# Up-projection tile pairs as seven block products instead of eight, with partial sums read from PSUM in mid accumulation

## The edit

Group 0 stays as it was. The other 20 pairs are computed as a 2x2 block product in the form of Strassen that Winograd gave: the contraction is cut in two halves of 512 and the positions in two halves of 528, and a value tile with its gate tile gives the other 2x2. Seven products (A11, S2, S1, S3, A12, A22, S4) replace eight. The positions of a half go in two matmuls of 264 columns, so a pair takes 7 x 4 x 3 x 2 = 168 matmuls of 264 columns in place of 144 of 352. The sums of activation blocks (t1 to t4) are made once, between group 0 and the first pair; the sums of weight blocks are made by GpSimd for each pair, with a rounding and a subtraction for each of seven 128x512 units, in a ring of five units. Six banks hold a pair; ScalarE and VectorE read a bank after its first product while the group stays open, and TensorE adds the next product into it after that. The activation buffer holds one group, the residual is scaled later, and two groups instead of three share the closing sums.

```diff
@@ -59,24 +59,36 @@
 
 FF = 5632 // P // 4
 NSLOT = 3
-TAIL = 3
-
-
-def ffn_panels():
-
-    order = [("u", 0, i) for i in range(4)]
-    for j in range(1, FF - TAIL + 1):
-        order += [("u", j, 0), ("u", j, 1), ("d", j - 1, 0), ("u", j, 2), ("u", j, 3), ("d", j - 1, 1)]
-    order += [("u", j, i) for j in range(FF - TAIL + 1, FF) for i in range(4)]
-    return order + [("d", j, s) for j in range(FF - TAIL, FF) for s in range(2)]
-
-
-PANEL = {key: P_FFN + q for q, key in enumerate(ffn_panels())}
-N_PANEL = P_FFN + len(PANEL)
+NUNIT = 5
+HN = T // 2
+QN = HN // 2
+KH = KT // 2
+HALF = KH * P
+PARTS = ("A11", "S1", "S2", "S3", "A12", "A22", "S4")
+
+
+def ffn_items():
+
+    order = [("u", 0, i) for i in (0, 2, 1, 3)] + [("p", 1, 0), ("d", 0, 0), ("d", 0, 1)]
+    for j in range(1, FF - 2):
+        order += [("p", j, 1), ("p", j + 1, 0), ("d", j, 0), ("d", j, 1)]
+    order += [("p", FF - 2, 1), ("p", FF - 1, 0), ("p", FF - 1, 1)]
+    return order + [("d", j, s) for j in (FF - 2, FF - 1) for s in range(2)]
+
+
+ITEMS = ffn_items()
+PANEL, N_PANEL = {}, P_FFN
+for item in ITEMS:
+    PANEL[item] = N_PANEL
+    N_PANEL += 2 if item[0] == "p" else 1
 WO_PANELS = range(P_OUT + 2, P_OUT + KT)
-TAIL_PANELS = range(N_PANEL - 2 * TAIL + NSLOT, N_PANEL)
-RING = [p for p in range(N_PANEL) if p not in WO_PANELS and p not in TAIL_PANELS]
+RING = [p for p in range(P_FFN + 4) if p not in WO_PANELS]
 SLOT = {p: r % NSLOT for r, p in enumerate(RING)}
+
+UNITS = [(item, part) for item in ITEMS[4:] for part in (PARTS if item[0] == "p" else (0, 1))]
+UNIT_READY = {unit: P_FFN + 4 + r + 1 for r, unit in enumerate(UNITS)}
+UNIT_RING = [unit for unit in UNITS if unit[0][0] == "p" or unit[0][1] < FF - 1]
+UNIT_SLOT = {unit: (2 + r) % NUNIT for r, unit in enumerate(UNIT_RING)}
...
-            order += [("u", j, i, n) for i in (2 * h, 2 * h + 1) for n in range(NT)]
-            if j <= FF - TAIL:
-                order += [("d", j - 1, m, n) for m in range(4 * h, 4 * h + 4) for n in range(NT)]
+    order += [("u", 0, i, n) for i in (2, 1) for n in (0, 1)]
+    order += [("u", 0, i, 2) for i in (0, 2, 1)] + [("u", 0, 3, n) for n in range(NT)]
+    for item in ITEMS[4:]:
+        if item[0] == "p":
+            order += [(b, 2 * item[1] + item[2], q) for b in "xyv" for q in range(2)]
+        elif item[1] < FF - 2:
+            order += [("d", item[1], m, n) for m in range(4 * item[2], 4 * item[2] + 4) for n in range(NT)]
...
+            def round_unit(unit, to, src):
+                count = UNIT_READY[unit]
+                nc.gpsimd.tensor_copy(to[:, 0, :], src).then_inc(w_hi, 1)
+                pool.wait_ge(w_hi, count)
+                nc.gpsimd.tensor_tensor(to[:, 1, :], src, to[:, 0, :].bitcast(F32), ALU.subtract).then_inc(w_ready, 1)
+                pool.wait_ge(w_ready, count)
+
+            def block_unit(unit, src):
+                unit_free(unit)
+                round_unit(unit, wu[:, UNIT_SLOT[unit], :, :], src)
+
+            def sum_unit(out, a, b, op, count):
+                nc.gpsimd.tensor_tensor(out, a, b, op).then_inc(w_sum, 1)
+                pool.wait_ge(w_sum, count)
+
+            def pair_part(item, part):
+                p, sums = PANEL[item], 4 * (2 * item[1] + item[2] - 2)
+                a1, a2 = raw[:, p % 2, 0:HALF], raw[:, p % 2, HALF:D]
+                g1, g2 = raw[:, (p + 1) % 2, 0:HALF], raw[:, (p + 1) % 2, HALF:D]
+                if part == "A11":
+                    pool.wait_ge(raw_in[p % 2], (p // 2 + 1) * 16)
+                    block_unit((item, part), a1)
+                elif part == "S1":
+                    pool.wait_ge(raw_in[(p + 1) % 2], ((p + 1) // 2 + 1) * 16)
+                    if sums == 0:
+                        pool.wait_ge(*ready(("u", 0, 1, NT - 1)))
+                    sum_unit(tmp[:, :], g1, g2, ALU.add, sums + 1)
+                    block_unit((item, part), tmp[:, :])
+                elif part == "S2":
+                    sum_unit(tmp[:, :], tmp[:, :], a1, ALU.subtract, sums + 2)
+                    block_unit((item, part), tmp[:, :])
+                elif part == "S3":
+                    sum_unit(g1, a1, g1, ALU.subtract, sums + 3)
+                    block_unit((item, part), g1)
+                elif part == "A12":
+                    block_unit((item, part), a2)
+                elif part == "A22":
+                    block_unit((item, part), g2)
+                else:
+                    sum_unit(tmp[:, :], a2, tmp[:, :], ALU.subtract, sums + 4)
+                    pool.sem_inc(raw_used, 2)
+                    block_unit((item, part), tmp[:, :])
...
+            def sums_low(kt):
+                h1, h2 = ((hb[:, 0, :], hb[:, 1, :]), (ST[:, 0, 0:T], ST[:, 1, 0:T]))[kt % 2]
+                pool.wait_ge(ts_hi, kt + 1)
+                nc.gpsimd.tensor_tensor(tb[:, 1, 1, kt, :], h1[:, HN:T], tb[:, 1, 0, kt, :].bitcast(F32), ALU.subtract)
+                nc.gpsimd.tensor_tensor(tb[:, 2, 1, kt, :], h2[:, 0:HN], tb[:, 2, 0, kt, :].bitcast(F32), ALU.subtract).then_inc(t34_lo, 1)
+
             for p in range(2, P_FFN + 2):
                 split(p)
             for n in range(NT):
@@ -429,8 +555,21 @@
                     h2_low(n, k)
                 if n == 0:
                     split(P_FFN + 2)
-            for p in range(P_FFN + 3, N_PANEL):
-                split(p)
+            split(P_FFN + 3)
+            sums_low(0)
+            sums_low(1)
+            pair_part(ITEMS[4], "A11")
+            sums_low(2)
+            pair_part(ITEMS[4], "S1")
+            sums_low(3)
+            for part in PARTS[2:]:
+                pair_part(ITEMS[4], part)
...
+            def term(pi, part, to, q, x, start):
+
+                w = wu[:, UNIT_SLOT[("p", pi // 2, pi % 2), part], :, :]
+                if q == 0:
+                    pe.wait_ge(w_ready, UNIT_READY[("p", pi // 2, pi % 2), part])
+                for k in range(KH):
+                    for i, (wi, xi) in enumerate(((0, 0), (0, 1), (1, 0))):
+                        last = mm(to, w[:, wi, k * P:(k + 1) * P], x[:, xi, k, q * QN:(q + 1) * QN],
+                                  start=(start and k == 0 and i == 0), stop=(k == KH - 1 and i == 2), skip_group_check=True)
+                return last
+
+            def up_pair(pi):
+                b11, b21, b22, t1 = XA[:, :, 0:KH, 0:HN], XA[:, :, KH:KT, 0:HN], XA[:, :, KH:KT, HN:T], XA[:, :, 0:KH, HN:T]
+                t2, t3, t4 = (tb[:, i, :, :, :] for i in range(3))
+                for q in range(2):
+                    term(pi, "A11", fill(("x", pi, q)), q, b11, True).then_inc(term_rdy, 1)
+                if pi == 2:
+                    pe.wait_ge(ts_lo, KH)
+                for q in range(2):
+                    term(pi, "S2", fill(("y", pi, q)), q, t2, True).then_inc(term_rdy, 1)
+                if pi == 2:
+                    pe.wait_ge(ts_lo, KH + 2)
+                for q in range(2):
+                    term(pi, "S1", fill(("v", pi, q)), q, t1, True).then_inc(term_rdy, 1)
+                if pi == 2:
+                    pe.wait_ge(t34_lo, KH)
+                for q in range(2):
+                    pe.wait_ge(part_rd, part_of("U2", pi, q))
+                    term(pi, "S3", bank(("y", pi, q)), q, t3, False).then_inc(term_rdy, 1)
+                for q in range(2):
+                    pe.wait_ge(s1_rd, seen(pi, q))
+                    term(pi, "A12", bank(("x", pi, q)), q, b21, False).then_inc(ready(("x", pi, q))[0], 1)
+                for q in range(2):
+                    pe.wait_ge(part_rd, part_of("U3", pi, q))
+                    term(pi, "A22", bank(("y", pi, q)), q, t4, False).then_inc(ready(("y", pi, q))[0], 1)
+                for q in range(2):
+                    pe.wait_ge(part_rd, part_of("C22", pi, q))
+                    term(pi, "S4", bank(("v", pi, q)), q, b22, False).then_inc(ready(("v", pi, q))[0], 1)
...
             open_banks = []
-            for j in range(FG - TAIL, FG - 1):
-                for m in range(KT):
-                    if j == FG - TAIL:
-                        open_banks.append(fill(("t", m, 0)))
-                    down_last(open_banks[m], m, 0, (j,))
             for m in range(KT):
-                down_last(open_banks[m], m, 0, range(FG - 1, FG))
+                open_banks.append(fill(("t", m, 0)))
+                down_last(open_banks[m], m, 0, (FF - 2,))
+            for m in range(KT):
+                down_last(open_banks[m], m, 0, (FF - 1,))
             for n in range(1, NT):
                 for m in range(KT):
-                    down_last(fill(("t", m, n)), m, n, range(FG - TAIL, FG))
+                    down_last(fill(("t", m, n)), m, n, (FF - 2, FF - 1))
...
+            def first_take(pi):
+                row_open(pi, 1)
+                for q in range(2):
+                    act.wait_ge(term_rdy, term_of("A11", pi, q))
+                    A(ub1[:, 2 + q * QN:2 + (q + 1) * QN], bank(("x", pi, q)), ACT.Copy).then_inc(s1_rd, 1)
+
+            def x_take(pi):
```

(307 more changed lines are left out.)

256 lines of the change are left out of this document (138 added, 118 removed).

## What the kernel has to compute

```python
D_MODEL, SEQ, DEC_SEQ, D_FF, CONV_W = 1024, 1024, 32, 2816, 3

def conv_ffn(h, conv_buf, w_up, b_up, conv_w, conv_b, w_down):
    T = h.shape[1]
    u = h @ w_up + b_up                       # 1056 positions in all x 1024 -> x 5632
    ctx = jnp.concatenate([conv_buf.astype(u.dtype), u], axis=1)
    uc = conv_b + sum(conv_w[j] * ctx[:, j:j + T] for j in range(CONV_W))
    a, g = jnp.split(uc, 2, axis=-1)
    return (a * jax.nn.gelu(g)) @ w_down, ctx[:, T:]

def trunk_layer(...):
    ...   # adaLN, windowed attention, mLSTM, projections, first LayerNorm: not touched
    h = x * (1 + sc2) + sh2
    f, conv_new = conv_ffn(h, conv_buf, prm['w_up'], prm['b_up'], prm['conv_w'], prm['conv_b'], prm['w_down'])
    x = layer_norm(ALPHA * x + g2 * f, prm['ln2_w'], prm['ln2_b'])
```

## Baseline

| | us |
|---|---|
| median of 3 runs | 1876.46 (1876.03 to 1879.82) |
| span of the profiled execution | 1878.7 |
| TensorE matmul busy | 1842.8 (98%) |
| VectorE busy | 997.5 (53%) |
| ScalarE busy | 599.2 (32%) |
| GpSimd busy | 543.8 (29%) |

### One profiled run, no edit

One profiled execution on the slowest core, in us unless ns is written; L12 is line 12 of the kernel. 1 busy time (PEld: TensorE's weight loads), 2 busy tenths in 40 slices (PEclk: granted clock), 3 DMA queues, 4 the chain that ended last, 5 costly groups with the idle time before them and its releaser, 6 DMA issues.

```text
span 1878.7 us, 28973 instructions
## 1 busy us (share of the span) xinstructions
PE 1842.8 (98%) x11799; PEld 1771.6 (94%) x11799; DVE 997.5 (53%) x1779; ACT 599.2 (32%) x1289; POOL 543.8 (29%) x306
## 2 busy tenths in 40 slices
PE   8999999999999999999999999999999999999996
PEld 6999888888999999899999999999999999999996
DVE  4837875674332234264345768436446545544477
ACT  3213444533222233243121563222222222222335
POOL 0432212212222222233336344333333323323320
PEclk9999999999999999999999999999999999999998
DMA  9543321113333344265343002111111111111102
GB/s 390 170 143 110 114 92 71 56 60 109 124 110 108 121 125 119 80 212 204 104 142 123 12 1 68 45 45 46 45 45 47 53 48 46 46 45 45 46 33 85
DMA packets 78749, 173.29 MB, mean 92 GB/s; under 512 B 9156, under 2 KB 42308, under 8 KB 78488
## 3 DMA queue, kind: packets, MB, share of 16 engines
q1 hardware_dynamic: 55112, 119.63, 19.6%
q10 hardware_dynamic: 23504, 51.80, 7.8%
HBM read 139.18 MB, written 32.24 MB: 91 GB/s over the span
## 4 chain that ended last, share of the span: by engine, by line
PE 93%; DVE 3%; DMA 1%; ACT 1%; DVEq 1%; issue 1%; ACTq 0%; POOL 0%; SPq 0%; POOLq 0%
PE acc L448 38%; PE px L718 17%; PE acc L718 10%; PE px L728 8%; PE acc L728 5%; PE px L695 2%; PE px L519 1%; PE acc L695 1%; PE px L548 1%; PE px L531 1%; PE px L545 1%; PE px L621 1%; PE px L620 1%; PE px L619 1%; PE px L533 1%; PE acc L757 1%
## 5 line engine op out<-in xcount | busy, mean ns | idle before, releaser
L448 PE MATMUL acc<-x_hilo_a,w_hilo 128*128 128x352 f32 x4032 | 664.4, 324 | 2.3 <-ACT x_c L839 1.7
L448 PEld LDWEIGHTS acc<-x_hilo_a,w_hilo 128*128 128x128 f32 x4032 | 643.0, 188 | 10.6 <-issue 9.9
L408 POOL CAST w_hilo<-w_raw 128x1024 fp32r<-128x1024 f32 x130 | 145.7, 1121 | 1173.9 <-PE acc L448 625.1
L410 POOL TENSOR_TENSOR w_hilo<-w_raw,w_hilo 128x1024 fp32r<-128x1024 f32 x130 | 334.6, 2574 | 10.4
L718 PE MATMUL px<-x_hilo_a,w_hilo 128*128 128x352 f32 x1968 | 319.7, 323 | 0.0
L718 PEld LDWEIGHTS px<-x_hilo_a,w_hilo 128*128 128x128 f32 x1968 | 315.9, 189 | 0.5 <-issue 0.5
L718 PE MATMUL acc<-x_hilo_a,w_hilo 128*128 128x352 f32 x1200 | 194.2, 321 | 0.0
L718 PEld LDWEIGHTS acc<-x_hilo_a,w_hilo 128*128 128x128 f32 x1200 | 191.4, 188 | 0.0
L728 PE MATMUL px<-ffn_act,w_hilo 128*128 128x352 f32 x864 | 145.2, 322 | 0.0
L728 PEld LDWEIGHTS px<-ffn_act,w_hilo 128*128 128x128 f32 x864 | 139.1, 188 | 0.2
L1457 DVE SCALAR_TENSOR_TENSOR c_state<-c_state,stage,px 128x257 f32<-128x257 f32 x36 | 17.3, 482 | 207.2 <-PE px L621 207.2
(11 more groups left out here) (247 smaller groups left out, 2187.4 us busy)
## 6 DMA issues: line engine op xcount, KB each, us to landing
w_raw<-in_w_panels SPq DMA_DIRECT2D x141, 512.0 KB, 3.5
z_spill<-stage ACTq DMA_DIRECT2D x41, 528.0 KB, 2.7
adaT_ring<-in_w_adaT SPq DMA_DIRECT2D x32, 512.0 KB, 4.6
stage<-z_spill ACTq DMA_DIRECT2D x20, 528.0 KB, 5.3
ada_ring<-in_w_ada SPq DMA_DIRECT2D x16, 512.0 KB, 13.7
zc<-z_spill SPq DMA_DIRECT2D x8, 1024.0 KB, 9.7
x_c<-in_x SPq DMA_DIRECT2D x8, 528.0 KB, 15.2
x_c<-in_x ACTq DMA_DIRECT2D x8, 528.0 KB, 3.9
```

Of the source, the lines that this page charges most:

```text
L408: nc.gpsimd.tensor_copy(to[:, 0, :], raw[:, s, :]).then_inc(w_hi, 1)
L410: nc.gpsimd.tensor_tensor(to[:, 1, :], raw[:, s, :], to[:, 0, :].bitcast(F32), ALU.subtract).then_inc(w_ready, 1)
L448: last = mm(acc[:, n, 0:NW], whl[:, slot, wi, k * P:(k + 1) * P], rhs[:, xi, k, n * NW:(n + 1) * NW], start=(k == 0 and j == 0), stop=(k = ...
```

## On the chip

| | before | after |
|---|---|---|
| median, us | 1877.39 (1876.03 to 1879.82) | 1895.15 (1894.27 to 1895.79) |
| span of the profiled execution, us | 1878.7 | 1894.0 |
| TensorE matmul busy, us | 1842.8 | 1808.4 |
| GpSimd busy, us | 543.8 | 897.0 |
| VectorE busy, us | 997.5 | 1115.0 |

The account below looks back on a forecast made before the run. The prediction took TensorE to bound the part that changes. Its terms were 1876.5 - 47 + 25 + 9 + 3 = 1866 us; it predicted 1865 us, range 1840 to 1885.

Parts of the forecast that it names:

- The gain: In the 20 pairs: 168 matmuls of 122.3 ns replace 144 of 159.0 ns per pair, removing 47 us.
- The rival for slower: In the pairs: weight load or late partial sums make a matmul 135 ns; about 1,909 us; chance of slower 0.20.
- The transition: Between group 0 and the first pair: idle TensorE of 13 us plus stalls of 4, 4 and some 4: 25 us.
- The wait: After group 0: its second tile's last bank is taken only after the fourth round of sums, TensorE idle 13 us.
- The three later stalls: After the first idle time: t1, first partial sums and late scaling of the residual add 4, 4 and some 4 us.
- The tail: At the end: 6 us more waiting for the last group and 3 us for VectorE's closing work.
- Its step for the closing LayerNorm: At the end: VectorE, busy 41.4 of 54 us, gets the same closing work against fewer matmuls, 3 us more.
- small waits for partial sums in the 20 pairs: In the 20 pairs: TensorE waits briefly for partial sums, 3 us in all.

Follow-up runs that it names:

- the constant alone: The kernel before with TAIL = 2 in place of 3, so two groups share the closing sums, no block products: 1892.65 us, ratio 1.008.

## Review

### Why the prediction was wrong

The forecast was 1865 us (its terms add up to 1866.5), 12 us faster; measured were 1895.15 us, 18 us slower. The main cause: costs that come once, at the start and at the end of the series of pairs, are larger than what 20 pairs save. The saving is 47 to 49 us. Leaving out only the making of the activation sums brought the kernel to 1865.17 us, 30.0 us less and 12.8 us under the kernel before. Giving the old kernel nothing but two groups in place of three in its closing sums made it 14.7 us slower. These two parts are 44.7 us of some 65 that are lost.

**The gain was right.** The prediction took a matmul of 264 columns as its columns at 2.4 GHz and the 12.3 ns that came on top of 352, together 122.3 ns. The trace has 121.7 ns, a period of two pairs and a down-projection went from 68.7 to 64.0 us, and neither the weight load nor GpSimd nor a partial sum holds TensorE up from the second pair to the one before the last. The rival for slower, 135 ns a matmul, did not come about; the kernel was slower all the same, by the other side of the sum. The Trainium skill (TensorE: Matmul & The Clock Gate, "Back-to-back issue gap") says that the spacing in a stream of load and matmul pairs is set by both. In this profile the spacing still follows the matmul alone at 264 columns of fp32r: 352 less 264 columns are 36.7 ns at 2.4 GHz, and the spacing fell by 37.3 ns.

**The transition was mis-sized: 25 us in the prediction, 37.4 measured.** The wait was the right one and in the right place: the first bank of the first pair, held by a row of group 0 that ScalarE takes only after the activation sums. It was put at 13 us and is 22.0 us. The step that failed is the end of the chain. The last sum was ready at 1156.1 us, near the 1155 us at which the prediction had the bank taken. But ScalarE must then make the first convolution row (until 1157.6 us), and VectorE must work off that row (until 1161.3 us), before the one row buffer is free and the bank can be taken; TensorE starts 5.9 us after the last sum. The other 3 us are that group 0 ended 2.1 us earlier than it was put, and the sums 1.1 us later. GpSimd, VectorE and ScalarE in the changed kernel:

```profile
1154.76 1.30 POOL L549 TENSOR_TENSOR h_sums<-stage,h_sums 128x528 fp32r<-128x528 f32 x1
1156.02 1.27 POOL L502 TENSOR_TENSOR w_sum<-w_sum,w_raw 128x512 f32<-128x512 f32 x1
1156.15 0.20 ACT L1353 ACTIVATE conv_out<-stage 128x2 f32<-128x2 f32 x1 [4.23 <-POOL h_sums L549]
...
1156.35 1.26 ACT L1359 ACTIVATE stage<-stage,ffn_consts_first 128x1058 f32<-128x1058 f32 x1
1157.35 0.61 POOL L492 CAST w_unit<-w_sum 128x512 fp32r<-128x512 f32 x1
1157.64 1.43 DVE L1879 SCALAR_TENSOR_TENSOR stage<-stage,ffn_consts_first 128x1058 f32<-128x1058 f32 x1 [5.33 <-ACT stage L1359]
...
1159.15 2.17 DVE L1883 SCALAR_TENSOR_TENSOR stage<-stage,ffn_consts_first 128x1058 f32<-128x1058 f32 x1
...
1161.45 0.54 ACT L1331 ACTIVATE stage<-acc,ffn_consts_first 128x352 f32<-128x352 f32 x1
...
1162.50 1.52 POOL L492 CAST w_unit<-w_raw 128x512 fp32r<-128x512 f32 x1
...
1164.10 2.18 POOL L494 TENSOR_TENSOR w_unit<-w_raw,w_unit 128x512 fp32r<-128x512 f32 x1
```

ScalarE's wait of 4.2 us shows one more thing: by the program's order GpSimd makes the weights of S1 (1149.0 to 1153.4 us) ahead of the last sums' low parts. No run changed that order.

The prediction took its lengths from rows in which an engine ran alone, and in the chain they are often longer: the same cast takes 0.61 or 1.52 us, and the subtraction 1.29 us elsewhere and 2.18 us here, when VectorE works on two SBUF operands beside it. The Trainium skill (GPSIMD Engine Reference, the specifications) has GpSimd share its SBUF interfaces with VectorE, with contention for VectorE instructions of two SBUF inputs; by that rule the rows agree, though no run here took one of the two away. What this added to the wait is not shown; the sums were ready within 1.1 us of the time put.

The three later stalls, put at 12 us together, were 7.5 us (2.5 for t1, 2.9 before the fourth product, 2.1 behind the late scaling of the residual). What the prediction left out altogether is the clock: after 22 us without a matmul it was 0.50, and some 7 of the 37.4 us are slower matmuls, not waits. The kernel before showed this already, with 30 matmuls of 352 columns ahead of its 2.5 us wait and 30 shortly behind it:

```profile
1783.93 4.93 PE L728 MATMUL px<-ffn_act,w_hilo 128*128 128x352 f32 x30
...
1802.25 6.23 PE L728 MATMUL px<-ffn_act_tail,w_tail_hilo 128*128 128x352 f32 x30
```

**The bank was only the first of the late things.** The table of TensorE's waits gives the 22.0 us to ScalarE's take of that bank. With this take moved ahead and nothing else changed the kernel took 1896.06 us, as before: TensorE then waited 12.5 us for the weights of S2 and 7.9 us for t1, and went into the third product at 1173.5 us instead of 1172.9. Only leaving the sums out removed most of the loss, down to 5.8 us. So the cost is the length of the chain that makes the sums on ScalarE, VectorE and GpSimd in turns, over two row buffers, beside the weights and the convolution of group 0, while TensorE has nothing else to do.

**The tail was mis-sized more than twofold: 9 us in the prediction, 20.9 measured.** The prediction had TensorE wait 6 us more while the last group is convolved, and it was 6.5 more (9.0 against 2.5). Its step for the closing LayerNorm failed: it took VectorE as busy 41.4 of 54 us, so with room to spare, and gave 3 us; measured are 13.6 us. They are the 74.6 us from the first closing sum to the end, against the 76.3 us of before less the 15.3 us of matmuls moved away; the other 7.3 us of the 20.9 arise ahead of it, mostly as that wait. The share was an average over a stretch in which TensorE's 18 matmuls a bank set the pace. VectorE is busy for about 56.7 us from the first closing sum to the end, and its instructions wait for each other and for ScalarE. With fewer matmuls the chain of work that ended last lies on VectorE there, and no longer on TensorE, and the stretch takes about 75 us whether 351 or 255 matmuls lie in it (76.3 us before, 74.6 us after, 73.4 us with the constant alone). From the last matmul of the down-projection to the end it is 20.0 us before (not the 24 us that were put ahead of the prediction) and 25.6 us after. A down-projection of 22.9 us moved out of the closing sums is paid in full further up, and its 15.3 us in the second and third column tile buy only 1.7 us here. In the old kernel the constant alone cost 14.7 us.

**The last three pairs were not in the prediction.** It counted 3 us of small waits for partial sums in the 20 pairs; from the second pair on there are none. But three pairs follow one another with no down-projection between them, and there GpSimd falls behind: S2 of the last pair comes 4.9 us late, and 24 matmuls at a lower clock follow. With the four weight sums of that pair left out the wait fell to 1.8 us and the kernel took 1891.5 us, 3.7 us less, in runs that spread over 5.5 us.

Not shown is what remains of the tail, 20.9 us against 14.7 for the constant alone; in the changed kernel TensorE waits 9.0 us for the last group, with the constant alone 3.6 us, and that difference of 5.4 us fits, but no run took it apart. Nor was a shorter chain for the sums tried, so how much of the 30.0 us each of the three engines in it costs stays open.

### What to carry to other kernels

A change that saves a little on each of many equal steps has to be weighed against what it costs once, at the seam before them and behind them; here 2.4 us on each of 20 pairs met 37 us at the one seam and 21 at the other. At a seam follow every engine's queue through to the last thing that TensorE needs, not to the first wait: freeing what the table of waits named gained nothing, since two more late operands stood behind it. Before matmuls are moved away from a closing phase, see how long the other engines' work in it is by itself; an engine busy 41 of 54 us can already be what sets the end.

### What the runs showed of the hardware

An idle TensorE costs twice. After 22.0 us without a matmul the granted clock was 0.50 (the 1.2 GHz level), and 24 matmuls took 4.7 us in place of 3.1 us again after waits of only 2.5 and 2.9 us; between group 0 and the second pair 29.5 us of waits brought some 7 us of slow matmuls. In the kernel before, 30 matmuls took 6.2 us in place of 4.9 us shortly after a single wait of 2.5 us. The Trainium skill (TensorE: Matmul & The Clock Gate, Part 1) describes a gate that passes either half or all of the pulses; the windows with 0.50 and with 1.00 agree.

A GpSimd cast of 128x512 took 0.61 us or about 1.52 us in the same kernel, and its subtraction 1.29 or 2.18 us, with 1.06 and 1.45 us on average over the steady part. GpSimd was busy for 47% of the span where it had been 29%, and still TensorE waited for its weights in one place only, for 4.9 us.
